# Row form of a per-token factor: through DRAM and a repeated load, in place of diagonal matmuls

### Which function is being tuned?

```python
def rms_norm(x, g):
    xf = x.astype(jnp.float32)
    y = xf * lax.rsqrt(jnp.mean(xf * xf, axis=-1, keepdims=True) + EPS)
    return (y * g.astype(jnp.float32)).astype(x.dtype)
...
    u = rms_norm(h, g_mix[i]) @ w_in[i]
    c_b, c_c, c_x, p_in, q, k, v = jnp.split(u, SPLITS, axis=-1)
    y_conv = c_b * causal_dwconv(c_c * c_x, w_conv[i])
    y_pool = multiscale_pool(p_in, w_pool[i], pool_scale[i])
    y_attn = stick_breaking_attention(to_heads(q), to_heads(k), to_heads(v))
    h = h + jnp.concatenate([y_conv, y_pool, y_attn], axis=-1) @ w_out[i]
    m = rms_norm(h, g_mlp[i]) @ w_up[i]
    h = h + jnp.square(jax.nn.relu(m)) @ w_down[i]
return rms_norm(h, g_final)[:, N_META:]
```

### What does the change do?

The factor in `r_tok` is stored to a DRAM array of [9, 128] by a DMA that ScalarE issues once the factor is made, element by element since the layout is turned. After its fifth save of values ScalarE waits for that store and issues two loads, which read the 1,024 and the 16 factors of the row and repeat them on all 128 partitions straight into `r_row`. The high and low parts of the factor, the two diagonal matrices, the six matmuls and the three copies out of PSUM are gone; VectorE waits for the two loads where it waited for its copies.

```diff
-            dve.wait_ge(r_tok_made, 1)
-            link(nc.vector.tensor_copy(r_tok_hi[:], r_tok[:, 0:NB + 1]))
-            link(nc.vector.tensor_tensor(r_tok_lo[:], r_tok[:, 0:NB + 1], r_tok_hi[:].bitcast(F32), ALU.subtract))
-            for r, d in ((r_tok_hi, diag_hi), (r_tok_lo, diag_lo)):
-                nc.vector.tensor_tensor(d[:, N_META:LP].rearrange("p (b t) -> p b t", t=P),
-                                        r[:, 1:NB + 1].bitcast(F32).unsqueeze(2).broadcast_to([P, NB, P]),
-                                        ident[:].unsqueeze(1).broadcast_to([P, NB, P]), ALU.mult).then_inc(diag_made, 1)
-                nc.vector.tensor_scalar(d[0:N_META, 0:N_META], ident[0:N_META, 0:N_META], r[0:N_META, 0:1].bitcast(F32), None,
-                                        ALU.mult).then_inc(diag_made, 1)
             for n in (Q_AT + 1, Q_AT + 2):
                 split_lo(n)
...
-            for i, (bank, c0, w) in enumerate(ROW_CUTS):
-                dve.wait_ge(row_ready, 1)
-                nc.vector.tensor_copy(r_row[:, c0:c0 + w], psum[:, bank, 0:w]).then_inc(r_ready, 1)
             for n in range(POOL_AT, POOL_AT + RING_B):
                 split_lo(n)
-            dve.wait_ge(r_ready, len(ROW_CUTS))
+            dve.wait_ge(r_ready, 32)
...
-            def row_stats():
-                pe.wait_ge(diag_made, 4)
-                pe.wait_ge(v_saved, NB)
-                for bank, c0, w in ROW_CUTS:
-                    n = N_META if w == N_META else P
-                    for i, d in enumerate((diag_hi, diag_lo)):
-                        ins = nc.tensor.matmul(psum[:, bank, 0:w], ones_r[0:n, :], d[0:n, c0:c0 + w], start=(i == 0), stop=(i == 1))
-                ins.then_inc(row_ready, 1)
...
             for j in range(PAIRS - 1):
                 queries(j)
-            row_stats()
             queries(PAIRS - 1)
...
             act.wait_ge(r_tok_made, 1)
+            nc.scalar.dma_start(r_dram.rearrange("b t -> t b"), r_tok[:, 0:NB + 1], allow_slow_non_contiguous=True).then_inc(r_stored, 16)
             act.wait_ge(sq_made, ROWS)
...
             for b in range(NB):
                 save_v(b, b)
+                if b == 4:
+                    act.wait_ge(r_stored, 16)
+                    nc.scalar.dma_start(r_row[:, N_META:LP], r_dram[1:NB + 1].rearrange("b t -> (b t)").partition_broadcast(P)).then_inc(r_ready, 16)
+                    nc.scalar.dma_start(r_row[:, 0:N_META], r_dram[0, 0:N_META].partition_broadcast(P)).then_inc(r_ready, 16)
             act.wait_ge(v_ready, NB + 1)
...
+          array("r_rows", [NB + 1, P], "Internal"), array("out", [P, D], "ExternalOutput"))
```

More of the change, by code:

```diff
@@ L77, in chunk_of, with trunk @@
     return MLP_AT + MLP.index((kind, f, j))
-def trunk(nc, xt, x_rows, vecs, w_pool, g_final, w_all, out):
+def trunk(nc, xt, x_rows, vecs, w_pool, g_final, w_all, r_dram, out):
     cursor = [-(-nc.sbuf_base // 64) * 64]
@@ L119, in trunk @@
     v_meta = at("v_meta", [P, ATTN], F32, KR + 2048)
-    diag_hi = at("diag_hi", [P, LP], F32R, KR + 4096)
-    diag_lo = at("diag_lo", [P, LP], F32R, KR + 4096 + LP * 4)
     k_hl = [at(f"k_hl{p}", [P, 2, LP], F32R, KR + p * 2 * LP * 4) for p in range(PAIRS)]
@@ L130, in trunk @@
     neg_f = at("neg_f", [P, P], F32, KF + P * 4)
-    ones_r = at("ones_r", [P, P], F32R, KF + 2048)
     o = AR
@@ L198, in trunk @@
     r_tok = const("r_tok", [P, NB + 2], F32)
-    r_tok_hi = const("r_tok_hi", [P, NB + 1], F32R)
-    r_tok_lo = const("r_tok_lo", [P, NB + 1], F32R)
     stats = const("stats", [P, 16], F32)
@@ L225, in trunk @@
     K_CUTS = [(0, 352), (352, 352), (704, 336)]
-    ROW_CUTS = [(5, N_META, BANK), (6, N_META + BANK, BANK), (7, 0, N_META)]
     K_UNITS = [("k", p, c) for p in range(PAIRS) for c in range(3)]
@@ L334, in trunk @@
         row_loaded = [sem(f"row_loaded{i}") for i in range(ROW_RING)]
-        ms_ready, sd_ready, diag_made, row_ready, r_ready = (
-            sem("ms_ready"), sem("sd_ready"), sem("diag_made"), sem("row_ready"), sem("r_ready"))
+        ms_ready, sd_ready, r_stored, r_ready = sem("ms_ready"), sem("sd_ready"), sem("r_stored"), sem("r_ready")
         r_tok_made, v_meta_made = sem("r_tok_made"), sem("v_meta_made")
@@ L712, in _ @@
             nc.vector.tensor_scalar(neg_one[:], ones[:], -1.0, None, ALU.mult).then_inc(tri_made, 1)
-            nc.vector.tensor_copy(ones_r[:], ones[:])
             dve.wait_ge(x_lo_done, len(X_PARTS))
@@ L1273, in program @@
           array("w_pool", [len(WINDOWS), HD, HD]), array("g_final", [D]), array("w_all", [CHUNKS, P, CW]),
-          array("out", [P, D], "ExternalOutput"))
+          array("r_rows", [NB + 1, P], "Internal"), array("out", [P, D], "ExternalOutput"))
     return nc
```

### What did one profiled run look like?

The page is one execution under the profiler, slowest core; times in us unless marked ns, Lnnn a source line. Parts: engine busy times, 40 slices in busy tenths (PEclk is TensorE's granted clock), DMA queues, the critical chain, the costliest instruction groups (busy, mean ns, idle before and its releaser), DMA issues.

```text
span 298.4 us, 3860 instructions; the slowest of 8 cores (291.1 to 298.4 us)
## 1 busy us (share of the span) xinstructions
PE 273.2 (92%) x1410; PEld 229.8 (77%) x1410; DVE 200.2 (67%) x290; ACT 168.2 (56%) x229; POOL 45.2 (15%) x56
## 2 busy tenths in 40 slices
PE   1899999989999999999997788997999999999981
PEld 0688888669999999999896565675888888876750
DVE  1568307066821264459999996899897878886973
ACT  3475767564121433335565282876877767676762
POOL 6000000100113233143021220007101102020100
PEclk9999999999999979999999597999999999999999
DMA  6999896528301200012229987579999999999801
GB/s 144 311 303 330 259 306 205 143 70 211 141 12 61 72 0 2 7 64 72 70 83 316 281 304 220 188 193 271 310 280 336 334 330 351 316 311 335 299 19 70
DMA packets 17219, 59.18 MB, mean 198 GB/s; under 512 B 2336, under 2 KB 2592, under 8 KB 17200
## 3 DMA queue, kind: packets, MB, share of 16 engines
q1 hardware_dynamic: 17200, 58.94, 63.2%
HBM read 58.41 MB, written 0.52 MB: 197 GB/s over the span
## 4 chain that ended last, share of the span: by engine, by line
PE 55%; DMA 17%; DVE 16%; issue 5%; ACT 4%; POOL 1%; SPq 1%; DVEq 0%; ACTq 0%
PE psum L1082 18%; DMA raw<-w_all 15%; PE psum L986 13%; PE psum L1212 6%; DVE rc_lo L696 4%; PE psum L1235 3%; PE psum L1005 2%; PE psum L1106 2%; PE psum L1140 2%; DVE rb_lo L696 2%; PE psum L1158 2%; DMA x_raw<-xt 2%; DVE sp L863 2%; PE psum L1031 1%; DVE sp_lo L881 1%
## 5 line engine op out<-in xcount | busy, mean ns | idle before, releaser
L696 DVE TENSOR_TENSOR rc_lo<-raw,rc_hi 128x1024 fp32r<-128x1024 f32 x49 | 60.1, 1257 | 8.1 <-ACT rc_hi L510 7.3
L696 DVE TENSOR_TENSOR rb_lo<-raw,rb_hi 128x1024 fp32r<-128x1024 f32 x39 | 46.9, 1221 | 23.4 <-ACT rb_hi L510 22.9
L510 ACT ACTIVATE rc_hi<-raw 128x1024 fp32r<-128x1024 f32 x49 | 50.3, 1056 | 10.4 <-DMA raw<-w_all 10.4
L1082 PE MATMUL psum<-xt_hl,rb_hi 128*128 128x352 f32 (+2 forms) x224 | 52.6, 321 | 1.3 <-DVE rb_lo L696 1.0
L510 ACT ACTIVATE rb_hi<-raw 128x1024 fp32r<-128x1024 f32 x39 | 40.6, 1055 | 18.2 <-PE psum L1082 10.7
L1082 PEld LDWEIGHTS psum<-xt_hl,rb_hi 128*128 128x128 f32 x224 | 38.4, 191 | 1.9 <-DVE rb_lo L696 1.4
L1082 PE MATMUL psum<-xt_hl,rb_lo 128*128 128x352 f32 (+2 forms) x112 | 35.5, 317 | 0.0
L986 PE MATMUL psum<-wv_hi,xt_hl 128*128 128x512 f32 x112 | 35.1, 393 | 0.0
L498 POOL TENSOR_TENSOR m_buf<-m_buf 128x512 f32<-128x512 f32 x8 | 13.8, 1728 | 88.1 <-ACT m_buf L666 88.1
L986 PEld LDWEIGHTS psum<-wv_hi,xt_hl 128*128 128x128 f32 x112 | 21.1, 188 | 4.7
L986 PE MATMUL psum<-wv_lo,xt_hl 128*128 128x512 f32 x56 | 21.9, 392 | 0.0
(11 more groups left out here) (182 smaller groups left out, 556.7 us busy)
## 6 DMA issues: line engine op xcount, KB each, us to landing
raw<-w_all SPq DMA_DIRECT2D x91, 512.0 KB, 9.5
row<-x_rows SPq DMA_DIRECT2D x9, 512.0 KB, 6.6
x_raw<-xt SPq DMA_DIRECT2D x7, 520.0 KB, 13.0
raw<-w_all SPq DMA_DIRECT2D x2, 256.0 KB, 4.7
x_tok<-x_rows SPq DMA_DIRECT2D x1, 512.0 KB, 5.0
g_final_b<-g_final SPq DMA_DIRECT2D x1, 512.0 KB, 10.8
out<-o_buf SPq DMA_DIRECT2D x2, 256.0 KB, 2.6
x_raw<-xt SPq DMA_DIRECT2D x1, 256.0 KB, 6.1
```

Source lines behind the costliest of these rows:

```text
L510: nc.scalar.activation(parts(n)[0], raw[raw_slot(n)][:], ACT.Copy).then_inc(hi_done, 1)
L696: nc.vector.tensor_tensor(lo, raw[raw_slot(n)][:], hi.bitcast(F32), ALU.subtract).then_inc(lo_done, 1)
L1082: ins = nc.tensor.matmul(dst, w, x, start=(k == 0 and i == 0), stop=(k == KT - 1 and i == len(passes) - 1))
```

### How long did it take before?

| | before |
|---|---|
| time, median of 3 runs | 298.06 us (297.76 to 300.15) |
| profiled execution, its own time | 300.18 us |
| its span, slowest core | 298.4 us |
| spans of the 8 cores | 291.1 to 298.4 us |
| busy: TensorE, VectorE, ScalarE, GpSimd | 273.2, 200.2, 168.2, 45.2 us |
| chain that ended last: TensorE, DMA, VectorE | 55%, 17%, 16% |
| L510 rounding of a chunk on ScalarE, mean | 1055 ns |
| L696 low part of a chunk on VectorE (rb), mean | 1221 ns |

### Faster or slower?

Change in run time: +3.7%.

| | before | after |
|---|---|---|
| time, median | 298.01 us | 309.36 us (307.49 to 311.09) |
| ratio to before | | 1.0368, interval 1.0322 to 1.0413 |
| spans of the 8 cores | 291.1 to 298.4 us | 297.4 to 308.5 us |
| DMA packets in all | 17,219 | 18,675 |

The change made the kernel 3.7% slower.

The account below looks back on a forecast made before the run. TensorE was taken as the bound where the change acts, with the chain of waits through the factor's row form. Of a 2.3 us gain, 1.6 us was counted on after the store's risk, giving 296.5 us, range 295.2 to 300.2.

Parts of the forecast that it names:

- What the change removes: Before the first pool unit: six matmuls and three copies leave the chain, unit starts near 64.6 instead of 66.88, gaining 2.3 us.
- the last query part: On TensorE before the first pool unit: would start at about 62.9 and take 1.66 us as before.
- the store's time: Store issued by ScalarE at about 50.4: 1,152 pieces of 4 bytes, estimated from a 128-piece load at 6 to 8 us.
- The path behind the store: From ScalarE's wait through load issue, saves, meta copy, roundings, scaling and subtraction: first pool unit about 7.7 us after landing.
- The bounds of 6.2 and 8.5 us: Store time at ScalarE's wait: 6.2 us keeps the whole 2.3 us gain, 8.5 us loses it all.
- The worst case named: Tiny pieces need 12 us or more, ScalarE waits to 62.5, last saves and splits slide: about 302 us.
- a quiet stretch for that load: Repeated load, issued near 58 in little traffic, lands before VectorE asks at about 68; a like one took 10.8 us.

### Why was the prediction wrong?

**The main cause.** The store of the factor writes 1,152 pieces of 4 bytes to DRAM on each of the 8 cores at about the same time. It took 10.7 to 22.9 us in the changed kernel, and while such stores were out all DMA of a core moved as little as 5 to 16 GB/s over stretches of 3 us, in one of which it had moved 310 before. With the store as 128 pieces of 36 bytes, and all else as in the change, the kernel ran at 0.984 of the time before (0.981 to 0.987) instead of 1.037. With 1,024 pieces of 64 bytes added to the old kernel at that place, the time was 0.9986 of before (0.9949 to 1.0024); with 1,152 pieces of 4 bytes there, and nobody waiting, two undisturbed executions took 299.90 and 303.37 against 298.95 us, and a weight chunk took 20.95 us. In the run with pieces of 36 bytes the row comes in a wrong order of tokens, with the same instructions and loads.

**What the change removes was judged rightly, and on the low side.** The forecast let the last query part (1.66 us) take the place of six matmuls (1.24 us), three copies (1.37) and a subtraction (1.14) that stood in one chain, and gave 2.3 us. With the 36-byte store the first pool unit started at 62.5 to 64.2 us over the cores, where it was 65.9 to 67.3 before, and the two undisturbed executions took 4.4 and 5.4 us less than 298.95. Why the end gained more than the start of the unit, about 3 us, was not settled.

**The step that failed is the store's time.** The prediction scaled a 13 KB load with 128 pieces, 3.3 us, to "6 to 8 us" for nine times as many pieces. It measured 22.9 us on the slowest core. The assumption that failed is that the time goes by the number of pieces: 1,024 pieces of 64 bytes landed in 3.2 to 4.9 us. The DMA engines went through the 4-byte pieces as fast as through others, in 1.3 to 3.4 us, in the run where nobody waited for the store; what lasted there is the 5.9 to 16.2 us from the last piece to the landing, against 0.5 to 0.8 us with 64 bytes. That the figure came from a load and not from a store is not what misled it: a store of 128 pieces, of 36 bytes, took 2.8 to 5.8 us.

**The path behind the store was half right, and its total partly luck.** The forecast put the first pool unit 7.7 us after the store lands; it started 8.5 us after, at 79.83 with the landing at 71.31. The 7.7 us follow ScalarE through three saves, the meta copy, two roundings and a small scaling to VectorE's subtraction for the pool weights. On the slowest core that subtraction was done at 78.4, after 7.1 us. It was not the last thing: the forecast had the last query part done by 64.6, before the wait for the store mattered, but its weight chunk is rounded behind the same wait. So the chain ran through that rounding (0.95 us), a subtraction (1.23) and the six query matmuls, which took 2.93 us at a granted clock of 0.50 in place of 1.66. The store was also issued at 48.39 and not at 50.4, which helped. The bounds of 6.2 and 8.5 us for a harmless store are 0.3 lower than the forecast's own terms give (64.6 or 66.88, less 50.4 and 7.7), too little to matter.

**The worst case named was too mild, and of the wrong kind.** It was a store of 12 us that holds ScalarE, for 302 us. The slow store also holds up other transfers. Where ScalarE's wait and the two loads stood behind the last rounding instead, ScalarE did not wait for the store on the slowest core, and yet a weight chunk took 17.1 us, the loads of the row 14.8 and 15.6, and the time was 311.49 us. The forecast had counted on a quiet stretch for that load; the old trace showed one, but the store takes the quiet away, in part for the loads that it delays. On the two cores of the changed kernel where the store landed first, after 10.7 and 11.6 us, the repeated load took 14.2 and 15.9 us.

**How the 11.4 us divide.** The added store alone, with the old matmuls still there, cost 1.0 and 4.4 us in its two undisturbed executions. The rest, and the gain that was to be had, went into waiting for the store or for the row behind it. The two cannot be added up exactly, since both act through the same transfers.

**What the Trainium skill says.** The Trainium skill's page "DMA: Bandwidth & Descriptors", section Specifications, gives 512 bytes as the least transfer for line rate, and says that below this the DMA engine reads, modifies and writes. The runs agree that the smallest writes are the bad ones, but here the loss stops far lower, somewhere between 4 and 36 bytes: 512 KB in 512-byte pieces landed in 3.9 to 4.2 us, 64 KB in 64-byte pieces in 3.2 to 4.9, slow by the byte yet harmless to the rest. That a partial write is read and rewritten would fit a long time from the last piece to the landing; but it does not say why 36 and 64 bytes escape it, and no run here looks inside a write, so the mechanism stays open.

### What carries over to other kernels?

Before a small tile takes a round trip over DRAM, look at the bytes in one contiguous piece of the store, not at the kilobytes or the number of pieces: a store in 4-byte pieces took 10 to 23 us and held up the weight loads, one in 36-byte or 64-byte pieces took 3 to 6 us and no weight chunk came late. If the layout must be turned, do it so that the store still writes longer runs, or turn it on an engine. And price an added transfer also by what it does to the transfers around it: a store that nobody waited for cost 1 to 4 us.

### What did the runs show of the hardware?

- A store of 4.5 KB in 4-byte pieces can take nearly four times as long as a 512 KB load (22.9 against 6.0 us on one core).
- Much of a slow store's time can lie behind its last piece. With nobody waiting for it, 1,152 pieces went through in 1.3 to 3.4 us and landed 5.9 to 16.2 us after the last; with 1,024 pieces of 64 bytes that lag was 0.5 to 0.8 us. In the changed kernel the pieces themselves were late too: on the slowest core the first went through 9.5 us after the issue at 48.39 and the last 11.0 us ahead of the landing; on three cores a few were still going through 0.4 to 1.6 us ahead of it.
- Its harm seems to cross cores: a core of the changed kernel waited 7.46 us for a weight chunk before its own store was issued, while the seven others had theirs out. With the store that nobody waited for, two more did, for 6.63 and 5.10 us. Without 4-byte pieces, no core waited over 1.95 us for a chunk in that stretch. All cores run the same program, so one core storing alone was not tried.
- In a stretch with little other traffic the same store still took 10.3 us, and with 512 pieces 8.6 us, on the one core that shows it. With its pieces 64 bytes apart, and more traffic, it took 21.9 us.
- The store's time varied by a factor of two between cores that run the same program: 10.7 us on the core that issued it at 45.84 us, 22.9 us on one that issued it at 48.39.
